# Rotary sines of later tiles in one run, and a down projection issued as six and two matmuls

## The diff under test

The sine and cosine arguments of the three pieces are now written into three output buffers, and three Sin instructions, each over one whole buffer, stand as one operation of ScalarE. Scratch moves to the buffer `z`, the stores get keys of their own, and the key that places this work changes. The scheduler's model adds 1.28 us where ScalarE changes its function table. In `down`, the eight matmuls of the first row block are two operations: six that need the first six activations, and two that need the last two. In the last block's norm, the second half's sum of squares gets its own resource name.

```diff
+ROT_AT = 100.0
...
+C_TABLE = 1.28
...
@@ Prog.order
             else:
+                if o["tab"] and table not in o["tab"]:
+                    table = o["tab"][0]
+                    st += C_TABLE
                 free[e] = st + o["cost"]
...
@@ the operations that use Exp, Sin, Tanh and Gelu name their table, e.g.
-        op("act", lambda e: e.activation(out=glv[:, :nt], in_=accv[:, :nt], func=AF.Gelu_apprx_tanh), [RACC], [RGL], c_act(nt))
+        op("act", lambda e: e.activation(out=glv[:, :nt], in_=accv[:, :nt], func=AF.Gelu_apprx_tanh), [RACC], [RGL], c_act(nt), tab=("gelu",))
...
-    def rot_table(n0, nb, scr, ot, O_, PK, pi=None):
+    def rot_args(n0, nb, scr, sarg, carg, S_, C_, PK, pi=None):
...
-        op("dve", lambda e: e.tensor_scalar(out=tq, in0=rr, scalar1=math.pi, scalar2=-math.pi, op0=ALU.min, op1=ALU.max), [R_], [Q_], c_dve(n_, 2))
-        op("act", lambda e: e.activation(out=ot[:, :, 1, :], in_=tq, func=AF.Sin), [Q_], [O_], c_act(n_))
+        op("dve", lambda e: e.tensor_scalar(out=sarg, in0=rr, scalar1=math.pi, scalar2=-math.pi, op0=ALU.min, op1=ALU.max), [R_], S_, c_dve(n_, 2))
...
-        op("dve", lambda e: e.tensor_scalar(out=rr, in0=rr, scalar1=math.pi, scalar2=-math.pi, op0=ALU.min, op1=ALU.max), [R_], [R_], c_dve(n_, 2))
-        op("act", lambda e: e.activation(out=ot[:, :, 0, :], in_=rr, func=AF.Sin), [R_, O_], [O_], c_act(n_))
+        op("dve", lambda e: e.tensor_scalar(out=carg, in0=rr, scalar1=math.pi, scalar2=-math.pi, op0=ALU.min, op1=ALU.max), [R_], C_, c_dve(n_, 2))
+
+    def rot_table(n0, nb, scr, ot, O_, PK):
+        rot_args(n0, nb, scr, ot[:, :, 1, :], ot[:, :, 0, :], [O_], [O_], PK)
+        op("act", lambda e: e.activation(out=ot, in_=ot, func=AF.Sin), [O_], [O_], c_act(2 * nb * 64), tab=("sin",))
...
@@ def down
-                op("pe", [lambda e, q=q, hs=hs, m=m, cols=cols, pd=pd: e.matmul(pd[:m, :], lhsT=al[q][0][:, cols], rhs=wdn[:, cs_[q] % 8, hs],
-                                                                                start=(q == 0), stop=(q == n - 1)) for q in range(n)],
-                   [a[1] for a in al] + [("wdn", c % 8) for c in cs_], [RD], n * C_MM)
+                for qs in ((range(n - 2), range(n - 2, n)) if s == 0 else (range(n),)):
+                    op("pe", [lambda e, q=q, hs=hs, m=m, cols=cols, pd=pd: e.matmul(pd[:m, :], lhsT=al[q][0][:, cols], rhs=wdn[:, cs_[q] % 8, hs],
+                                                                                    start=(q == 0), stop=(q == n - 1)) for q in qs],
+                       [al[q][1] for q in qs] + [("wdn", cs_[q] % 8) for q in qs], [RD], len(qs) * C_MM)
...
@@ stage "rot"
-    for n0 in (9, 17, 25):
-        hbf = hb.rearrange("p a c -> p (a c)").bitcast(F32).rearrange("p (n two i) -> p n two i", n=8, two=2)
-        rot_table(n0, 8, [yc[:, 0], yc[:, 1], hc_sb[:, 0], hc_sb[:, 1]], hbf, ("rto",), [("rt", q) for q in range(4)], posinv)
-        dma(rot_s[:, n0:n0 + 8], hbf, [("rto",)], [("rot_s", n) for n in range(n0, n0 + 8)], ("rot", 0), 524288)
+    zt = [z[:, j, 2:2 + TT] for j in range(4)]
+    bufs = [(w.rearrange("p a c -> p (a c)"), k) for w, k in ((yc, "ro0"), (hc_sb, "ro1"))] + [(hb.rearrange("p a c -> p (a c)").bitcast(F32), "ro2")]
+    outs = []
+    for n0, (buf, k) in zip((9, 17, 25), bufs):
+        ov = buf.rearrange("p (n two i) -> p n two i", n=8, two=2)
+        outs.append((n0, buf, ov, (k,)))
+        rot_args(n0, 8, zt, ov[:, :, 1, :], ov[:, :, 0, :], [(k,)], [(k,)], [("rt", q) for q in range(4)], posinv)
+    op("act", [lambda e, w=w: e.activation(out=w, in_=w, func=AF.Sin) for _, w, _, _ in outs], [o[3] for o in outs], [o[3] for o in outs], 3 * c_act(1024), tab=("sin",))
+    for n0, _, ov, k in outs:
+        dma(rot_s[:, n0:n0 + 8], ov, [k], [("rot_s", n) for n in range(n0, n0 + 8)], ("rot", n0), 524288)
...
-    span = {..., "rot": (80.0, 60.0), ...}
+    span = {..., "rot": (ROT_AT, 1.0), ...}
```

More of the change, by code:

```diff
@@ L72, in __init__, with add @@
         self.prog = {}
-    def add(self, eng, fn, reads=(), writes=(), cost=0.1, dma_key=None, nbytes=0, lead=0.0, stage=None, nb=0.0):
+    def add(self, eng, fn, reads=(), writes=(), cost=0.1, dma_key=None, nbytes=0, lead=0.0, stage=None, nb=0.0, tab=None):
         idx = len(self.ops)
@@ L101, in add @@
         self.ops.append(dict(eng=eng, fns=fns, deps=deps, dma_key=dma_key, idx=idx, cost=cost, nbytes=nbytes,
-                             lead=lead, stage=st, at=at, w=writes, nb=nb))
+                             lead=lead, stage=st, at=at, w=writes, nb=nb, tab=tab))
         return idx
@@ L129, in order @@
         free = {e: 0.0 for e in engs}
+        table = None
         cand = {e: [] for e in engs}
@@ L382, in dma, with op @@
               nbytes=nbytes, lead=lead, stage=stage, nb=nb)
-    def op(eng, f, reads, writes, cost, lead=0.0, stage=None):
-        P.add(eng, f, reads, writes, cost=cost, lead=lead, stage=stage)
+    def op(eng, f, reads, writes, cost, lead=0.0, stage=None, tab=None):
+        P.add(eng, f, reads, writes, cost=cost, lead=lead, stage=stage, tab=tab)
     ctr = {"sm": 0, "sf": 0, "pm": 0, "pf": 0, "rot": 0, "sbf": 0, "retb": 0, "hb": 0, "stg": 0, "slab": 0, "act": 0, "hc": 0, "yc": 0, "op": 0, "fb": 0, "wug": 0}
@@ L485, in build_program @@
             if ti == 0:
-                op("act", lambda e, h=h: e.activation(out=mask2s[:, h, :], in_=ef[:, 0:DEC], func=AF.Exp, scale=LG[h]), [("pt", 6)], [("mask2s", h)], 0.22)
+                op("act", lambda e, h=h: e.activation(out=mask2s[:, h, :], in_=ef[:, 0:DEC], func=AF.Exp, scale=LG[h]), [("pt", 6)], [("mask2s", h)], 0.22, tab=("exp",))
             else:
-                op("act", lambda e, h=h: e.activation(out=mask2[:, h, :], in_=ef, func=AF.Exp, scale=LG[h]), [("pt", 6)], [("mask2", h)], 0.3)
+                op("act", lambda e, h=h: e.activation(out=mask2[:, h, :], in_=ef, func=AF.Exp, scale=LG[h]), [("pt", 6)], [("mask2", h)], 0.3, tab=("exp",))
         op("dve", lambda e, L=L: e.tensor_scalar(out=tv, in0=pidx_f, scalar1=-1.0, scalar2=float(L - 1), op0=ALU.mult, op1=ALU.add), [("pt", 5)], [("pt", 7)], 0.2)
         for h in range(H):
-            op("act", lambda e, ti=ti, h=h: e.activation(out=te_t[:, ti, h:h + 1], in_=tv, func=AF.Exp, scale=LG[h]), [("pt", 7)], [("te_t",)], 0.2)
+            op("act", lambda e, ti=ti, h=h: e.activation(out=te_t[:, ti, h:h + 1], in_=tv, func=AF.Exp, scale=LG[h]), [("pt", 7)], [("te_t",)], 0.2, tab=("exp",))
         op("dve", lambda e: e.tensor_scalar(out=tv, in0=pidx_f, scalar1=1.0, scalar2=None, op0=ALU.add), [("pt", 5)], [("pt", 7)], 0.2)
         for h in range(H):
-            op("act", lambda e, ti=ti, h=h: e.activation(out=epsfs[:, ti, h:h + 1], in_=tv, func=AF.Exp, scale=-2.0 * LG[h]), [("pt", 7)], [("epsfs",)], 0.2)
+            op("act", lambda e, ti=ti, h=h: e.activation(out=epsfs[:, ti, h:h + 1], in_=tv, func=AF.Exp, scale=-2.0 * LG[h]), [("pt", 7)], [("epsfs",)], 0.2, tab=("exp",))
     op("dve", lambda e: e.tensor_scalar(out=te_t, in0=te_t, scalar1=SC, scalar2=None, op0=ALU.mult), [("te_t",)], [("te_t",)], 0.2)
@@ L505, in build_program @@
     op("dve", lambda e: e.tensor_copy(out=pos_fp0, in_=pos_i), [("pt", 8)], [("pos_fp0",)], 0.2)
-    def rot_table(n0, nb, scr, ot, O_, PK, pi=None):
+    def rot_args(n0, nb, scr, sarg, carg, S_, C_, PK, pi=None):
         n_ = nb * 64
         pos_, inv_, PI = (pos_fp0, inv_f0, [("pos_fp0",), ("inv_f0",)]) if pi is None else (pi[:, 0:33], pi[:, 33:97], [("pos_fp",), ("inv_f",)])
-        ang, tq, ki, rr = [a[:, 0:n_].rearrange("p (n i) -> p n i", i=64) for a in scr]
+        ang, tq, ki, rr = [w[:, 0:n_].rearrange("p (n i) -> p n i", i=64) for w in scr]
         ki = ki.bitcast(I32)
@@ L654, in post @@
         out_of = lambda hs: out_res if hs.stop - hs.start == D else [out_res[hs.start // 512]]
-        sq = lambda hs, ss: op("act", lambda e: e.activation(out=sq_out[:m, hs], in_=src_ap[:, hs], func=AF.Square, accum_out=ss), src_of(hs) + [RS], [RS] + sq_res, c_act(hs.stop - hs.start, 0, 1))
+        sq = lambda hs, ss, rs: op("act", lambda e: e.activation(out=sq_out[:m, hs], in_=src_ap[:, hs], func=AF.Square, accum_out=ss), src_of(hs) + [rs], [rs] + sq_res, c_act(hs.stop - hs.start, 0, 1))
         whole, halves = slice(0, D), (slice(0, 512), slice(512, D))
         if part is None:
-            sq(whole, ssa)
+            sq(whole, ssa, RS)
             op("dve", lambda e: e.tensor_scalar(out=aa, in0=ssa, scalar1=1.0 / D, scalar2=EPS, op0=ALU.mult, op1=ALU.add), [RS], [RS], 0.16)
@@ L663, in post @@
         else:
+            RS2 = ("st" + sk[1], c, 2)
             sa2 = st_tile[:m, c + 3:c + 4]; a2 = st_tile[:m, c + 4:c + 5]
-            sq(halves[0], ssa)
+            sq(halves[0], ssa, RS)
             op("dve", lambda e: e.tensor_scalar(out=aa, in0=ssa, scalar1=1.0 / D, scalar2=EPS, op0=ALU.mult, op1=ALU.add), [RS], [RS], 0.16)
             gw(halves[0])
-            sq(halves[1], sa2)
```

(21 more changed lines are left out.)

## The program it belongs to

```python
def rotary(x, pos):
    inv = ROPE_BASE ** (-jnp.arange(0, d, 2, dtype=jnp.float32) / d)
    ang = pos.astype(jnp.float32)[:, None] * inv[None, :]
    cos = jnp.cos(ang)[:, None, :]
    sin = jnp.sin(ang)[:, None, :]
    ...
    return jnp.concatenate([x1 * cos - x2 * sin, x2 * cos + x1 * sin], axis=-1).astype(x.dtype)

def layer(...):
    h = rms_norm(x, pre_mix_w)
    p = h @ w_in
    ...                                   # rotary on q and k, chunkwise retention, short convolution
    x = x + rms_norm(jnp.concatenate([o, yc], axis=-1) @ w_out, post_mix_w)
    h2 = rms_norm(x, pre_ffn_w)
    u, c_ffn_new = causal_dwconv(h2 @ w_up, c_ffn, ffn_conv_w)
    f = (jax.nn.gelu(u, approximate=True) * (h2 @ w_gate)) @ w_down
    x = x + rms_norm(f, post_ffn_w)
```

## The kernel as it stood

| what | value |
|---|---|
| three timed runs | 2019.32, 2054.67 and 2166.11 us, median 2054.67 |
| profiled execution, its time | 2019.94 us |
| span of its slowest core (core 3) | 2018.4 us |
| spans of all cores | 2001.4 to 2018.4 us |
| busy: TensorE / VectorE / ScalarE / GpSimd | 1958.4 / 1274.0 / 979.4 / 490.9 us |
| TensorE busy from 200 to 250 us | 38.52 of 50 us |
| ScalarE busy from 200 to 250 us | 41.22 of 50 us |
| chain that ended last | TensorE 86%, DMA 6%, VectorE 3%, ScalarE 3% |

### Its profile

How to read it: one execution, slowest core, us unless ns; L and a number is a source line. 1 busy time by engine, 2 the same in 40 slices (tenths; PEclk the granted TensorE clock), 3 DMA queues, 4 the chain that set the end, 5 groups by cost and what they waited for, 6 DMA issues and landing times.

```text
span 2018.4 us, 29839 instructions; the slowest of 8 cores (2001.4 to 2018.4 us)
## 1 busy us (share of the span) xinstructions
PE 1958.4 (97%) x10823; PEld 934.6 (46%) x10823; DVE 1274.0 (63%) x2317; ACT 979.4 (49%) x1933; POOL 490.9 (24%) x1031
## 2 busy tenths in 40 slices
PE   6999799999999999999999999999999999999997
PEld 3454344444444444444444444444444444444443
DVE  6777756667668655674656836667456755567455
ACT  6576885763344454343543444434433445334323
POOL 4653111102432421123211332115121232112001
PEclk9999999999999999999999999999999999999999
DMA  9945888977446534463435643537343544435332
GB/s 286 263 142 166 279 250 272 299 247 269 148 162 200 222 126 167 157 214 135 167 126 178 208 162 105 188 138 243 127 166 133 186 183 141 158 128 195 136 131 111
DMA packets 109955, 369.12 MB, mean 183 GB/s; under 512 B 8952, under 2 KB 43856, under 8 KB 97648
## 3 DMA queue, kind: packets, MB, share of 16 engines
q1 hardware_dynamic: 109536, 367.11, 53.7%
q10 hardware_dynamic: 272, 0.10, 0.0%
HBM read 313.50 MB, written 53.68 MB: 182 GB/s over the span
## 4 chain that ended last, share of the span: by engine, by line
PE 86%; DMA 6%; DVE 3%; ACT 3%; issue 1%; POOL 1%; SPq 0%; ACTq 0%; POOLq 0%; DVEq 0%
PE pF L923 36%; PE pF L1011 19%; PE pM L733 9%; PE pM L772 7%; PE pM L871 5%; DMA kte<-w_gate 2%; DMA x_sb<-xp 2%; PE pM L923 1%; PE pF L733 1%; PE pT L635 1%; PE pF L871 1%; DMA v_sb<-w_down 1%; PE pT L677 1%; PE pM L1011 1%; PE pF L772 1%
## 5 line engine op out<-in xcount | busy, mean ns | idle before, releaser
L923 PE MATMUL pF<-hT,wug 128*128 128x512 bf16 x3856 | 866.2, 379 | 9.1 <-DVE act L934 7.7
L923 PEld LDWEIGHTS pF<-hT,wug 128*128 128x128 bf16 x3856 | 372.5, 98 | 446.3 <-DVE act L934 9.8
L1011 PE MATMUL pF<-wdn,act 128*128 128x512 bf16 x1846 | 422.6, 380 | 10.4 <-DVE act L934 8.7
L926 ACT ACTIVATE up_sb<-pF 128x512 f32<-128x512 f32 x241 | 143.2, 594 | 336.4 <-PE pF L923 333.7
L929 DVE SCALAR_TENSOR_TENSOR acc<-up_sb,cvec,acc 128x512 f32<-128x512 f32 x256 | 192.2, 751 | 150.7 <-ACT acc L928 150.5
L1011 PEld LDWEIGHTS pF<-wdn,act 128*128 128x128 bf16 x1846 | 179.0, 98 | 226.4 <-issue 10.2
L934 DVE TENSOR_TENSOR act<-pF,gl 128x512 bf16<-128x512 f32 x230 | 158.5, 689 | 135.1 <-ACT gl L933 121.7
L933 ACT ACTIVATE gl<-acc 128x512 bf16<-128x512 f32 x256 | 160.0, 625 | 115.5 <-DVE acc L931 114.9
L927 POOL COPY halo_f<-up_sb 128x2 f32<-128x2 f32 x256 | 61.1, 238 | 633.6 <-ACT up_sb L926 633.0
L733 PE MATMUL pM<-slab,hT 128*128 128x512 bf16 x856 | 202.7, 384 | 4.1 <-ACT slab L582 3.0
L931 DVE SCALAR_TENSOR_TENSOR acc<-up_sb,cvec,acc 128x512 f32<-128x512 f32 x256 | 199.4, 779 | 5.0
(11 more groups left out here) (375 smaller groups left out, 2235.7 us busy)
## 6 DMA issues: line engine op xcount, KB each, us to landing
wug<-wug_s SPq DMA_DIRECT2D x208, 512.0 KB, 3.6
wdn<-wdn_s SPq DMA_DIRECT2D x28, 2048.0 KB, 8.0
slab<-slab_s SPq DMA_DIRECT2D x54, 1024.0 KB, 4.9
x_sb<-xp SPq DMA_DIRECT2D x32, 512.0 KB, 7.1
stg<-w_up SPq DMA_DIRECT2D x32, 512.0 KB, 9.8
wug_s<-wug SPq DMA_DIRECT2D x32, 512.0 KB, 10.3
yp<-x_sb SPq DMA_DIRECT2D x31, 512.0 KB, 4.4
stg<-w_in SPq DMA_DIRECT2D x18, 512.0 KB, 10.4
```

Of the source, the lines that this page charges most:

```text
L923: op("pe", [lambda e, k=k, u=u, pp=pp: e.matmul(pp[:, :nt], lhsT=wug[:, sl, u, k, :], rhs=hT[:, k, :nt], start=(k == 0), stop=(k == 7)) fo ...
L926: op("act", lambda e: e.activation(out=upv[:, 2:2 + nt], in_=PU[:, :nt], func=AF.Copy), [RU, RUP], [RUP], c_act(nt))
L1011: op("pe", [lambda e, q=q, hs=hs, m=m, cols=cols, pd=pd: e.matmul(pd[:m, :], lhsT=al[q][0][:, cols], rhs=wdn[:, cs_[q] % 8, hs], start=(q ...
```

## Expected

TensorE was taken as the bound, busy 1958.4 of 2018.4 us, leaving about 60 us idle. Down projection 5 us plus sines 3 us gave 8 us off 2019.9 us, about 2012 us, range 2000 to 2050 us.

## Measured

Run time stayed within half a per cent, down by 0.35%.

The kernel after takes 2012.13 us, the median of 10 runs, against 2019.9 us of the kernel before in 10 runs beside it. The ratio is 0.9965 with a 95% interval of 0.9956 to 0.9974, so the change returns 0.35%, about 7 us.

A forecast was written before the change was run, and what follows sets the result against it.

The forecast's parts named there:

- The sum: Whole kernel: 5 us from the down projection plus 3 us from the sines, 8 us off 2019.9 us, about 2012 us.
- two shares: TensorE's waits: 5 us of 8.7 us before down matmuls, 3 us of 5.3 us at gelus behind table loads, taken as returned.
- The split: Down projection: six matmuls of a group need only earlier activations and run ahead of the last two; 5 us returned.
- That covers most such waits: Down projection: 2.7 us of matmuls from both column halves run ahead, against 12 waits of at most 2.5 us.
- The sines: ScalarE, 180 to 420 us: fewer table loads save 7 to 9 us there; TensorE gains 3 us where gelus delay activations.
- three waits: TensorE waits of 1.42, 1.80 and 2.08 us, where a gelu behind table loads delays an activation; 3 of 5.3 us returned.
- The way to the other side: Joined sines hold ScalarE 6.3 us before the gelus, TensorE mostly stands, later groups lose as much; ends near 2030 us.

## Looking back

### Why the prediction was right

**The sum.** The forecast was 8 us off, 2012 us; the measured ratio of 0.9965 is 7 us off, and the median is 2012.13 us. With the split alone the kernel took 0.9971 of the time before, with the joined sines alone 0.9986; the product is 0.9957, inside the measured interval (0.9956 to 0.9974), so the two add as far as the runs can tell, and the split gives about two thirds. The new resource name in the last norm stood only in the whole change, and the table cost in the scheduler's model only together with the joined sines; what each gives by itself was not measured. The main cause of the measured outcome is that TensorE no longer stands still in front of the down projections: its waits there for the last activations fell from 8.7 us in 12 waits to 2.8 us in one, on the slowest core of each kernel. The forecast took its two shares, 5 of 8.7 us and 3 of 5.3 us, with reasons but with no number that gives them, so it is in part luck that the sum came within 1 us.

**The split, forecast 5 us, measured 5.9 us (3.4 to 8.1).** The forecast said that six of a group's eight matmuls need only earlier activations and can run ahead while TensorE would wait. The mechanism was right, and it was shown from both sides: the split alone brought the gain (2013.39 us, ratio 0.9971), and the same two operations with the six made to wait for all eight activations gave it back (2019.0 us, ratio 0.9986 like the joined sines alone, with the waits back at 8.1 us in 11). On the mean of the eight cores the split alone brings the next to last down group forward by 3.3 us (from 1944.2 to 1940.9 us, the mean of its start in the eight timelines), and the end stretch, from there to the last down matmul, takes 2.6 us less on the six cores in which the last 64 matmuls took 13.97 us before; 3.3 + 2.6 agrees with the 5.9 us of the timed runs. Two things were outside the sum. The last group got more than its wait: the finer operations let the scheduler set the sample's cache transposes, with a wait of 0.68 us, behind the last down matmul. And the slow last group of some cores (15.59 in place of 13.97 us) disappeared.

**"That covers most such waits".** The forecast said that of the matmuls of both column halves 2.7 us can run ahead, which covers most waits of at most 2.5 us. On the slowest core it covers all but the longest. The longest, 2.5 us before and 2.8 us after, is in the stage in which half of tile 2's chunks are done, where a group has four activations; there the split leaves two matmuls, not six, to run ahead, 0.4 us of a column half (the timeline of core 3 after shows 2 matmuls at 502.32 us, then the wait).

**The sines, forecast 3 us, measured 2.8 us (0.8 to 4.8).** The size agrees, but the path was another one. The forecast said that the table loads in front of a gelu delay activations, and read three waits, 5.3 us in all, of which it took 3 us. ScalarE lost 8.6 us of work, as forecast (7 to 9 us), and with the joined sines alone the waits for activations from 150 to 300 us went, from 6.8 to 0.8 us on the mean of the eight cores. But waits for weight casts and for pieces of the norms came in their place: the sum of TensorE's waits there was 10.9 us before and 11.1 us with the joined sines alone. What those 2.8 us of the slowest core come from is therefore open. The cores differ less (8.3 to 13.4 us of such waits, 6.6 to 16.0 before), and the time is that of the slowest; over all eight cores of the timed runs behind the ratio the mean span fell by 1.3 us only (2010.3 to 2009.1 us). That table loads do cost TensorE time is supported: with six loads put back between the gelus, and TensorE's order unchanged, the kernel took 2014.04 us, ratio 0.9975, and TensorE waited some 2 us more from 150 to 300 us on the mean of the cores (12.8 against 10.6 us). It waited for weight casts that stood behind the loads on ScalarE, and not for activations, as the forecast had it. It is not settled, because the interval of that ratio (0.9964 to 0.9986) overlaps that of the kernel after.

**The way to the other side did not open.** It was feared that the joined run would hold ScalarE in front of the gelus. The scheduler put it at 265 us among the down projections, where TensorE works through down matmuls from 255 to 276 us and ScalarE has no gelu from 260 to 285 us; no instruction waited for it.

**The range** of 2000 to 2050 us was wide upward because the three runs of before that the forecast knew went up to 2166.11 us; the median of 2012.13 us needed none of that room.

### What to carry to other kernels

A matmul group that accumulates over pieces made one after another should wait piece by piece, at least for the last two: the early part is work that fits into a wait that here came back in almost every group, and it gives the scheduler something to put ahead of small jobs at the end. Functions of one table belong in one run, placed where the busiest engine needs nothing of ScalarE. And where an engine's queue is shortened, read who waits next: here ScalarE gave 8.6 us back and the time fell by 2.8 us (0.8 to 4.8), while waits for weight casts and norms came in the place of those that went. Read such waits on all cores, too: the slowest core alone showed a gain of 2.6 us in its waits that the mean of the eight did not have.

### What the hardware showed that was not expected

Short stops of TensorE can be followed by a drop of its clock that costs more than they last. In the kernel after, on core 3, a wait of 0.74 us, a row of matmuls 16 columns wide and a wait of 1.44 us come together near 220 us; in the windows that follow (us, busy time of TensorE, its weight loads, VectorE, ScalarE and GpSimd, then the granted clock, the DMA share and GB/s) the clock fell to its lower level:

```profile
218.00:222.00 4.00, 2.45 (x66) 1.96 (x67) 3.51 (x12) 3.53 (x9) 0.18 (x1) 0.82 1.07 348
222.00:227.00 5.00, 5.00 (x13) 1.81 (x12) 3.45 (x8) 2.57 (x6) 0.37 (x2) 0.50 0.95 300
227.00:232.00 5.00, 5.00 (x38) 2.40 (x37) 2.86 (x6) 2.49 (x5) 0.31 (x2) 0.97 0.90 197
```

A granted clock of 0.50 is 1.2 GHz of 2.4 GHz. The 32 matmuls at 221.33 us took 10.04 us, where 32 others at 235.47 us took 7.07 us, so the drop cost 3 us, more than the two waits of 2.2 us. The same row of up and gate matmuls was slow on six of the eight cores (8.2 to 10.0 us); on cores 1 and 2 it took 7.08 us behind the same stops of 0.74 and 1.4 us. The slow last group of the kernel before is the same: after waits of 0.68 and 1.46 us, with small transposes between, the last 64 matmuls took 15.59 us on core 3, and the granted clock was 0.68 over the 4 us from 1994 us. This is not the same on all cores. In the three profiles in which the last group waits like this, it struck 2 of 8 cores (the kernel before), 3 of 8 (the joined sines alone) and 6 of 8 (the split with all matmuls made to wait), 11 of 24. In the three profiles in which six matmuls run ahead (the kernel after, the split alone, the one with loads put back) it struck none of 24. So the stops went together with the drop there, but what decides on which cores it comes was not found.
